# One RWKV-7 and convolution layer on 8 cores: the state stage's recurrence laid out by the parity of the head

## The chip, the cores and the metric

The kernel is one launch on the 8 cores of one Trainium2 chip (two dies of four cores). The time is the device time of the slowest core in microseconds, the median of several runs. Per core there are TensorE (PE, matrix products), VectorE (DVE), ScalarE (ACT), GpSimd (POOL) and SyncE (SP, which issues transfers). SBUF and PSUM have 128 partitions; a PSUM bank holds 512 f32 in each.

## What is computed

A layer on 4096 tokens of 1024 channels: RMSNorm, one input projection, two head groups, one output projection. What the change touches is the recurrence of the first group, 8 heads of 64:

```python
def step(state, inp):
    r_t, w_t, k_t, v_t, kk_t, a_t = inp
    sa = jnp.einsum('bhvk,bhk->bhv', state, -kk_t)
    state = (state * w_t[:, :, None, :]
             + sa[..., None] * (kk_t * a_t)[:, :, None, :]
             + v_t[..., None] * k_t[:, :, None, :])
    y = jnp.einsum('bhvk,bhk->bhv', state, r_t)
    return state, y
...
kk = split_heads(k * k_k[l]).astype(jnp.float32)
kk = kk * lax.rsqrt(jnp.maximum(jnp.sum(kk * kk, axis=-1, keepdims=True), 1e-24))
k = k * (1.0 + (a - 1.0) * k_a[l])
o = wkv7_scan(rh, split_heads(decay), kh, vh, kk, split_heads(a))
```

## The kernel before

Each core owns 512 tokens of the output. Stages follow one another: own projections and the convolution; the **state stage**, in which every core runs the recurrence over all 4096 tokens (it needs k, v and the decay, not r); the y stage for the own tokens, and the output projection. The change is in the state stage (`state_phase`) alone.

The state stage works on 32 tiles of 128 tokens, each of two chunks of 64. A **slot** s does three things at once on neighbouring tiles: e (tile s+1: rates, decays, keys), i (tile s: the triangular inverse) and c (tile s-1: the recurrence proper). The order on every engine is written out by hand; `hook(n)` and `fill(n)`, n from 0 to 11, spread the projections of later tiles over the slot. A unit is 128 channels of 256 tokens, 24 matmuls of 256 columns (f32r); even slots take five units, 120 matmuls, so ten at each `fill`, odd slots four, 96 and eight. In `hook(n)` DVE scales a finished unit (L1118), ACT makes two copies (L851, L852) and POOL mixes neighbouring tokens (L1016 to L1018). In every second slot DVE also computes an inverse root in small steps (`tick`), and PE spreads it ("rs", L1488).

Products of PE go to a ring of six PSUM banks (`Ring`), in the order of `slot_steps`; a bank can be filled again once the step six places earlier was drained. The steps of one slot on PE:

- lora_w, lora_a: rates (64 rows by 128 columns, L1415).
- aa0, aa1: for each chunk and pair of heads, 128x128 weights of BK against A (L1424). A holds each head's 64 channels with zeros on the other head's rows, so one product has all of both heads. DVE takes from it the masked A_Ak (L1158) and L_T (L1159). L_mask carries rho, the key's norm.
- y0, x0, s0, y1, x1, s1: the recurrence for the two chunks, eight heads each (`per_head`, L1343): y = A_Ak with X_V, copied by ACT to Y; x = the inverse with Y, scaled by rho on DVE into X_V (L1183); s = B_K with X_V, added to S on DVE (L1191), scaled by the decay (L1195) back into X_V, and copied by ACT to S (L940). All heads of a chunk lie on one partition half (`mine`), chunk 1 on the lower one.
- bkT0, bkT1, vT: transposes; kk: sums of squares by head, 2 columns (L1444).
- q2, u2, q4, u4, ..., q32, d32: the inverse of the 64x64 unit triangular matrices of 8 heads x 2 chunks by doubling. A level b needs q = L with U (`level_q`, L1356), masked by DVE into Q (L1213), u = U_T with Q (`level_ud`, L1369), added by DVE into U (L1222), and then DVE turns U (transposition, L1230) into U_T. U and Q hold both chunks in one 128-row block with zeros off the diagonal, so a level product is 128x64 weights against 64 columns, eight in number. The last level gives d32 (L1376), added to U_T (L1240).

Thus the slot's head on DVE is: aa steps, first two columns of U_T (L1164, L1165), first turn (L1168), four scans of the decay logs (L1174), then x0 (L1183), on which PE's s0 waits; y1 waits for the state. Form_A (L1253) makes A for the next slot.

## Time and profile before

| | us |
|---|---|
| median of 3 runs | 1675.17 (1671.85 to 1675.97) |
| span of the profiled execution, slowest core | 1671.6 |
| spans of the 8 cores | 1663.3 to 1671.6 |
| PE busy | 1464.9 (88%), 15674 matmuls |
| DVE busy | 1240.9 (74%) |
| ACT busy | 762.1 (46%) |
| POOL busy | 599.6 (36%) |

The 40 slices of the page show PE at nine tenths or more from the 8th slice to the 34th, with a granted clock of nine tenths or more from the 9th on, and DVE at about eight. Busy time is the union of the spans of instructions. A matmul's span holds its way through the array, so consecutive ones overlap; their pace is read from their starts. The page's own chain of work that ended last covers the output stage alone.

### The profile page before, as it was taken

The numbers are of one execution on the slowest core, as the hardware profiler recorded it, in microseconds if no ns is written. First come the engines' busy times: TensorE is split into PE (matmuls) and PEld (weight loads), VectorE is DVE, ScalarE is ACT, GpSimd is POOL, SyncE is SP. The second block draws the span as 40 slices with busy tenths as digits, with TensorE's granted clock in tenths as the row PEclk, the third lists the DMA queues.
The fourth block names the chain that finished last, engine by engine and source line by source line (L and its number), as shares of the span: only waits on it lengthen the run. The fifth ranks groups of instructions, "written<-read, shape, count | busy, mean of one in ns | idle before, by whom it ended". The sixth has DMA issues, their size and how long they took to land. (4 is left out here: it accounts for less than half of the span.)

```text
span 1671.6 us, 38316 instructions; the slowest of 8 cores (1663.3 to 1671.6 us)
## 1 busy us (share of the span) xinstructions
PE 1464.9 (88%) x15674; PEld 1337.0 (80%) x15674; DVE 1240.9 (74%) x2270; ACT 762.1 (46%) x1653; POOL 599.6 (36%) x740
## 2 busy tenths in 40 slices
PE   4687647999999999999999999999999999865958
PEld 3677536899898989889898989889898989764736
DVE  1799844677888888888888888887888887873172
ACT  3222245545555554554555555454555554321141
POOL 1465513534343434434343434434343433301030
PEclk9887666799999999999999999999999999995669
DMA  6311414100000001010000000010000101207411
GB/s 139 101 63 46 139 66 120 52 27 27 27 26 27 27 27 35 27 44 27 27 27 27 27 27 27 27 52 27 27 27 27 39 33 43 83 27 248 144 64 51
DMA packets 55838, 88.80 MB, mean 53 GB/s; under 512 B 29776, under 2 KB 32848, under 8 KB 53616
## 3 DMA queue, kind: packets, MB, share of 16 engines
q1 hardware_dynamic: 55664, 86.35, 16.3%
q8 instruction: 125, 2.05, 0.5%
q14 instruction: 49, 0.40, 0.1%
HBM read 72.69 MB, written 13.65 MB: 52 GB/s over the span
## 5 line engine op out<-in xcount | busy, mean ns | idle before, releaser
L1323 PE MATMUL b_pj<-b_x_hi,b_w_hi 128*128 128x256 f32 x1152 | 341.8, 297 | 32.7 <-DVE b_w_lo L1093 31.7
L1323 PE MATMUL b_pj<-b_x_lo,b_w_hi 128*128 128x256 f32 x1152 | 341.2, 296 | 0.0
L1323 PE MATMUL b_pj<-b_x_hi,b_w_lo 128*128 128x256 f32 x1152 | 340.7, 296 | 0.0
L1323 PEld LDWEIGHTS b_pj<-b_x_hi,b_w_hi 128*128 128x128 f32 x1152 | 222.9, 194 | 41.4 <-issue 26.7
L851 ACT ACTIVATE b_keep<-b_raw,b_mu 128x256 f32<-128x256 f32 x144 | 73.3, 509 | 361.7 <-DVE b_raw L1118 360.4
L1016 POOL COPY b_carry<-b_raw 128x1 f32<-128x1 f32 x144 | 40.1, 278 | 542.0 <-ACT b_raw L852 541.7
L1323 PEld LDWEIGHTS b_pj<-b_x_hi,b_w_lo 128*128 128x128 f32 x1152 | 223.2, 194 | 6.4
L1323 PEld LDWEIGHTS b_pj<-b_x_lo,b_w_hi 128*128 128x128 f32 x1152 | 222.9, 193 | 6.4
L1356 PE MATMUL b_bank<-b_U,b_L_T 128*64 128x64 f32 x2560 | 184.0, 225 | 11.6 <-DVE b_U L1222 9.6
L1356 PEld LDWEIGHTS b_bank<-b_U,b_L_T 128*64 128x64 f32 x2560 | 161.9, 138 | 33.6 <-DVE b_U L1222 13.3
L1230 DVE STREAM_TRANSPOSE b_U_T<-b_U 64x512 f32<-64x512 f32 x256 | 180.7, 706 | 6.0
L1222 DVE TENSOR_TENSOR b_U<-b_U,b_bank 64x256 f32<-64x256 f32 x256 | 106.2, 415 | 85.8 <-PE b_bank L1369 81.8
L1369 PE MATMUL b_bank<-b_Q,b_U_T 128*64 128x64 f32 x2048 | 148.0, 226 | 8.0 <-DVE b_Q L1213 7.8
L1213 DVE TENSOR_TENSOR b_Q<-b_bank,shape_consts_state 64x256 f32<-64x256 f32 x320 | 133.6, 417 | 27.2 <-PE b_bank L1356 21.9
L1369 PEld LDWEIGHTS b_bank<-b_Q,b_U_T 128*64 128x64 f32 x2048 | 130.3, 139 | 26.2 <-DVE b_Q L1213 12.0
L585 PE MATMUL a_pj<-a_x_hi,a_w_hi 128*128 128x272 f32 x320 | 104.3, 326 | 48.7 <-DVE a_raw L539 27.6
L585 PEld LDWEIGHTS a_pj<-a_x_hi,a_w_hi 128*128 128x128 f32 x320 | 71.2, 222 | 51.7 <-issue 51.7
L1174 DVE TENSOR_TENSOR_SCAN b_log_W<-shape_consts_state,b_log_W 128x128 f32<-128x128 f32 x128 | 105.3, 878 | 3.7 <-POOL b_log_W L1045 3.7
L585 PE MATMUL a_pj<-a_x_hi,a_w_lo 128*128 128x272 f32 x320 | 102.0, 319 | 0.0
L585 PE MATMUL a_pj<-a_x_lo,a_w_hi 128*128 128x272 f32 x320 | 101.7, 318 | 0.0
L1049 POOL TENSOR_TENSOR b_k_mod<-b_k_mod,b_mix 128x512 f32<-128x512 f32 x32 | 46.7, 1461 | 135.6 <-ACT b_k_mod L895 135.6
L1017 POOL TENSOR_TENSOR b_mix<-b_raw,b_keep 128x255 f32<-128x255 f32 x144 | 91.6, 636 | 0.0
(203 smaller groups left out, 3150.8 us busy)
## 6 DMA issues: line engine op xcount, KB each, us to landing
b_xT<-in_xT_seen SPq DMA_DIRECT2D x16, 1024.0 KB, 4.9
b_xT<-in_x_seen SPq DMA_DIRECT2D x16, 1024.0 KB, 4.8
...
```

What stands on the lines that cost most here:

```text
L585: last = pe.matmul(pj[b][h][:], w[:, st, kb], x[:, kb, hs], start=kb == 0 and n == 0, stop=kb == KB - 1 and n == 2)
L851: act.activation(keep[:, g % 2], raw[:, g % 2], ACT.Copy, scale=mq[:, o:o + 1])
L1016: pool.tensor_copy(carry[:, m % 2, o:o + 1], past[:, b, RB - 1:RB])
L1017: pool.tensor_tensor(out[:, 1:], past[:, b, 0:RB - 1], keep[:, b, 1:], ADD)
L1049: pool.tensor_tensor(km[:], km[:], mixed_units(U_K, e, NP), MUL).then_inc(km_ready, 1)
L1174: last = v.tensor_tensor_scan(cum[:, p], cst("run"), cum[:, p], 0.0, MUL, ADD)
L1213: last = v.tensor_tensor(Q[mine(ck), :, ck], q, over(cst(f"level{b}")[0:CH], NH), MUL)
L1222: last = v.tensor_tensor(cols, cols, u, ADD)
L1230: last = v.transpose(ut[mine(ck)], U[mine(ck), :, ck])
L1323: last = pe.matmul(pj[g % 2][:], w[:, kb, cs], x[:, m % 2, kb], start=kb == 0 and n == 0, stop=kb == KB - 1 and n == 2)
L1356: last = pe.matmul(by_chunk((f"q{b}", s))[:, h], LT[:, h], even_cols(U[:, h], b), start=True, stop=True)
L1369: last = pe.matmul(by_chunk((f"u{b}", s))[:, h], UT[:, i % 2, h], Q[:, h], start=True, stop=True)
```

## The change

Heads of even number lie on the upper 64 partitions, those of odd number on the lower, for y, x and the state, whatever the chunk; both chunks are columns. A has no zeros. L is made only in 32x32 blocks: the diagonal ones (L_T) and the one off the diagonal in each 64 (L_T_off); A_Ak comes from products of its own (ak0, ak1). The inverse is doubled up to 16 in compact 32x32 blocks, four along the 128 partitions: a level is 32 products of 32x32 against 16 columns, and DVE works on 128 partitions with half or a quarter of the columns. The remaining quarter of each 64 comes from L_T_off (`off_q`, `off_d`); ACT spreads the blocks into inverse_T (by scales of 1 and 0) and copies Q_off. x comes in four banks instead of two. The state S is kept by POOL from the sum T, not copied by ACT; ACT brings rho into the order of heads. S is stored by two transfers instead of one. The ring has 27 or 28 steps a slot instead of 24 or 25. The diff's core (a line of "..." stands for what is left out, removed lines above all, which stand in the listing above; indentation is cut):

```diff
 def slot_steps(s, tiles):
     e, i, c = (0 <= s + 1 < tiles), (0 <= s < tiles), (0 <= s - 1 < tiles)
...
+    steps = [("lora_w", e), ("lora_a", e), ("L", i), ("ak0", i), ("ak1", i), ("y0", c), ("bkT0", i), ("bkT1", i),
+ ("x00", c), ("x01", c), ("kk", e),
+ ("q2", i), ("s0", c), ("u2", i), ("y1", c), ("q4", i), ("x10", c), ("x11", c), ("u4", i), ("q8", i),
+ ("s1", c and s < tiles), ("u8", i), ("q16", i), ("vT", i), ("u16", i), ("q32", i), ("d32", i),
  ("rs", s % 2 and 0 <= (s + 3) // 2 < tiles // 2)]
     return [name for name, there in steps if there]
...
         for m, unit in units_due(s, point):
             keep_unit(m, unit)
...
     if has_e:
         ring.wait_filled(act, ("lora_w", s))
         if e >= 1:
...
     if has_i:
         act.wait_ge(A_ready, i + 1)
+        if i >= 2:
+            ring.wait_filled(act, ("y1", s - 1))
         for ck in range(2):
             for h in range(2):
                 last = act.activation(every_second(AS[mine(ck), i % 2, ck], h),
-                                      A[half(h), :, ck, h], ACT.Copy)
+                                      A[half(h), :, ck], ACT.Copy)
         last.then_inc(AS_ready, 1)
     hook(0)
     if has_i:
...
         act.wait_ge(W_ready, e + 1)
         if e >= 3:
             act.wait_ge(S_ready, 2 * (e - 2))
...
+            act.wait_ge(S_kept, 2 * (e - 2))
+        act.activation(WE[:, e % 3], W[:, :, :, CH], ACT.Copy).then_inc(WE_ready, 1)
+        act.wait_ge(rho_ready, e + 1)
+        if e >= 2:
+            act.wait_ge(L_ready, e - 1)
+        for par in range(2):
+            for ck in range(2):
+                last = act.activation(rhs[half(par), e % 2, ck],
+                                      rho[mine(ck), e % 3].rearrange("p (a two) -> p two a", two=2)[:, par], ACT.Copy)
+        last.then_inc(rhs_ready, 1)
     hook(2)
...
     hook(3)
     if has_c:
         ring.wait_filled(act, ("y1", s))
...
     hook(9)
     if 0 <= s + 2 < tiles:
         lora_tanh(s + 2)
+    if has_i:
+        act.wait_ge(turned, (len(LEVELS) + 1) * (i + 1))
+        if i >= 2:
+            ring.wait_filled(act, ("x11", s - 1))
+        act.activation(IT[:, i % 2, :, 0:QB], UT[:], ACT.Copy, scale=cst("sides")[:, 0:1])
+        act.activation(IT[:, i % 2, :, QB:], UT[:], ACT.Copy, scale=cst("sides")[:, 1:2]).then_inc(diag_ready, 1)
     hook(10)
+    if has_i:
+        ring.wait_filled(act, ("q32", s))
+        for par in range(2):
+            last = act.activation(QO[quad(par, 1)], ring.blocks(("q32", s), QB)[quad(par, 1)], ACT.Copy)
+        ring.drained(last, ("q32", s))
     hook(11)
     if ("rs", s) in ring.at:
         m = (s + 3) // 2
...
         pool.wait_ge(k0_ready, e + 1)
         pool.tensor_tensor(tha[:], tha[:], k0[:], MUL).then_inc(t2_ready, 1)
     hook(1)
+    def keep_state(ck):
+        if c == tiles - 1 and ck == 1:
+            return
+        pool.wait_ge(S_ready, 2 * c + ck + 1)
+        if c >= first_own:
+            pool.wait_ge(state_kept[ck], 2 * 16 * (c - first_own + 1))
+        pool.tensor_tensor(S[:], T[:], bc(WE[:, c % 3, :, ck], HD), MUL).then_inc(S_kept, 1)
     if has_e:
-        pool.wait_ge(rho_ready, e + 1)
+        pool.wait_ge(rhs_ready, e + 1)
         if e >= 1:
             pool.wait_ge(L_ready, e)
-        pool.tensor_tensor(LM[:], over(cst("before"), NH), bc(rho[:, e % 3], CH), MUL).then_inc(LM_ready, 1)
+        pool.tensor_tensor(LM[:], over(cst("sooner"), NH), bc(rhs[:, e % 2].rearrange("p c a -> p (c a)"), QB),
+                           MUL).then_inc(LM_ready, 1)
     hook(2)
+    if has_c:
+        keep_state(0)
     hook(3)
     hook(4)
     hook(5)
...
         next(steps, None)
-    ut = UT[:, i % 2]
     if has_i:
         v.wait_ge(LM_ready, i + 1)
         if i >= 1:
             ring.wait_filled(v, ("q32", s - 1))
+        ring.wait_filled(v, ("L", s))
+        ch.link(v.tensor_tensor(LD[:], halves(("L", s))[:, 0], LM[:], MUL))
+        ch.link(v.tensor_tensor(odd_cols(U0T[:], 1), odd_cols(LD[:], 1), odd_cols(over(cst("pair"), NH), 1), MUL))
+        ch.link(v.tensor_tensor(odd_cols(U0T[:], 1), odd_cols(U0T[:], 1), odd_cols(over(cst("eye"), NH), 1), ADD))
+        v.transpose(U[:], U0T[:]).then_inc(turned, 1)
+        for par in range(2):
+            rows = quad(par, 0)
+            last = v.tensor_tensor(LO[rows], halves(("L", s))[rows, 1],
+                                   bc(rhs[rows, i % 2].rearrange("p c a -> p (c a)"), QB), MUL)
+        ring.drained(last, ("L", s))
+        ring.wait_drained(v, ("L", s))
+        v.sem_inc(L_ready, 1)
         if i >= 2:
             ring.wait_filled(v, ("y1", s - 1))
...
+        for par in range(2):
+            ak = ring.whole((f"ak{par}", s))
+            ring.wait_filled(v, (f"ak{par}", s))
+            for ck in range(2):
+                last = v.tensor_tensor(every_second(AS[half(ck), i % 2, ck], par), ak[half(ck)],
+                                       over(cst("before")[half(ck)], NP), MUL)
+            ring.drained(last, (f"ak{par}", s))
     hook(0)
     if has_e:
         v.wait_ge(aff_ready, e + 1)
...
     def take_x(ck):
...
+        for par in range(2):
+            ring.wait_filled(v, (f"x{ck}{par}", s))
+            ring.drained(v.tensor_tensor(every_second(XV[mine(ck), c % 2, ck], par), ring.whole((f"x{ck}{par}", s))[mine(ck)],
+                                         bc(rho[mine(ck), c % 3].rearrange("p (a two) -> p two a", two=2)[:, par], HD), MUL),
+                         (f"x{ck}{par}", s))
     def take_state(ck):
         if c == tiles - 1 and ck == 1:
             return
         to = mine(1 - ck)
         ring.wait_filled(v, (f"s{ck}", s))
-        ring.drained(v.tensor_tensor(T[to], ring.heads((f"s{ck}", s))[to], S[to], ADD), (f"s{ck}", s))
+        if 2 * c + ck >= 1:
+            v.wait_ge(S_kept, 2 * c + ck)
+        ring.drained(v.tensor_tensor(T[:], ring.whole((f"s{ck}", s)), S[:], ADD), (f"s{ck}", s))
         ring.wait_drained(v, (f"s{ck}", s))
         nxt = XV[to, (c + ck) % 2, 1 - ck]
         wait_kept(v, X_kept[1 - ck], c - 2 + ck)
-        v.tensor_tensor(nxt, T[to], bc(WE[to, c % 3, ck], HD), MUL).then_inc(S_ready, 1)
+        for par in range(2):
+            last = v.tensor_tensor(every_second(nxt, par), T[half(par)], bc(WE[half(par), c % 3, :, ck], HD), MUL)
+        last.then_inc(S_ready, 1)
     hook(1)
     if has_c:
...
     def level_q(b):
         if level_runs(s):
             ring.wait_filled(v, (f"q{b}", s))
...
+            ring.drained(v.tensor_tensor(Q[:], ring.blocks((f"q{b}", s), QB // 2), over(cst(f"level{b}"), NH), MUL),
+                         (f"q{b}", s))
     def level_u(b):
         if level_runs(s):
             ring.wait_filled(v, (f"u{b}", s))
...
+            cols = even_cols(U[:], b)
+            u = ring.blocks((f"u{b}", s), QB // 2).rearrange("p h (n t) -> p h n t", t=b)
+            ring.drained(v.tensor_tensor(cols, cols, u, ADD), (f"u{b}", s))
     def turn(b):
         if level_runs(s):
             ring.wait_drained(v, (f"u{b}", s))
...
+            if b == LEVELS[0] and i >= 1:
+                ring.wait_filled(v, ("d32", s - 1))
+                v.wait_ge(diag_ready, i)
+            v.transpose(UT[:], U[:]).then_inc(turned, 1)
+    def level_d():
         if level_runs(s):
...
+            ring.wait_filled(v, ("d32", s))
+            v.wait_ge(diag_ready, i + 1)
+            for par in range(2):
+                rows = quad(par, 0)
+                last = v.tensor_copy(IT[rows, i % 2, :, QB:], ring.blocks(("d32", s), QB)[rows])
+            ring.drained(last, ("d32", s))
+    def form_A():
         if not has_e:
             return
...
+        v.wait_ge(W_ready, e + 1)
+        v.wait_ge(k0_ready, e + 1)
+        if e >= 1:
+            ring.wait_drained(v, ("ak1", s))
+            v.wait_ge(AS_ready, e)
+        v.tensor_tensor(A[:], chunked(k0[:]), W[:, :, :, 0:CH], MUL).then_inc(A_ready, 1)
     level_q(2)
     if has_c:
...
         if not has_i:
             return
         if b == LEVELS[0]:
-            pe.wait_ge(turned, len(LEVELS) * i + 1)
+            pe.wait_ge(turned, (len(LEVELS) + 1) * i + 1)
         else:
             ring.wait_drained(pe, (f"u{b // 2}", s))
         ring.before_fill(pe, (f"q{b}", s))
...
+        out, cols = ring.blocks((f"q{b}", s), QB // 2), even_cols(U[:], b)
+        for j in range(NH):
+            for n in range(P // QB):
+                rows = slice(n * QB, (n + 1) * QB)
+                last = pe.matmul(out[rows, j], LD[rows, j], cols[rows, j], start=True, stop=True)
         ring.filled(last, (f"q{b}", s))
-    def level_ud(b):
+    def level_u(b):
         if not has_i:
             return
         ring.wait_drained(pe, (f"q{b}", s))
...
+        pe.wait_ge(turned, (len(LEVELS) + 1) * i + 1 + LEVELS.index(b))
+        ring.before_fill(pe, (f"u{b}", s))
+        out, ut = ring.blocks((f"u{b}", s), QB // 2), U0T if b == LEVELS[0] else UT
+        for j in range(NH):
+            for n in range(P // QB):
+                rows = slice(n * QB, (n + 1) * QB)
+                last = pe.matmul(out[rows, j], ut[rows, j], Q[rows, j], start=True, stop=True)
+        ring.filled(last, (f"u{b}", s))
+    def off_q():
+        if not has_i:
+            return
+        ring.wait_drained(pe, (f"u{LEVELS[-1]}", s))
+        ring.wait_drained(pe, ("L", s))
+        ring.before_fill(pe, ("q32", s))
+        out = ring.blocks(("q32", s), QB)
+        for j in range(NH):
+            for par in range(2):
+                last = pe.matmul(out[quad(par, 1), j], LO[quad(par, 0), j], U[quad(par, 0), j], start=True, stop=True)
+        ring.filled(last, ("q32", s))
+    def off_d():
+        if not has_i:
+            return
+        ring.wait_drained(pe, ("q32", s))
+        pe.wait_ge(turned, (len(LEVELS) + 1) * (i + 1))
+        ring.before_fill(pe, ("d32", s))
+        out = ring.blocks(("d32", s), QB)
+        for j in range(NH):
+            for par in range(2):
+                last = pe.matmul(out[quad(par, 0), j], QO[quad(par, 1), j], UT[quad(par, 1), j], start=True, stop=True)
+        ring.filled(last, ("d32", s))
     def form_y(ck):
...
             ring.wait_drained(pe, ("vT", s - 1))
             pe.wait_ge(AS_ready, c + 1)
...
+        out = ring.whole((f"y{ck}", s))
+        per_head(f"y{ck}", lambda h: AS[:, c % 2, ck, h], lambda h: XV[:, c % 2, ck, h], lambda h: out[half(h % 2), h // 2])
     def form_x(ck):
         ring.wait_drained(pe, (f"y{ck}", s))
         ring.wait_drained(pe, ("d32", s - 1))
...
+        for par in range(2):
+            ring.before_fill(pe, (f"x{ck}{par}", s))
+        for p in range(NP):
+            for par in range(2):
+                last = pe.matmul(ring.whole((f"x{ck}{par}", s))[mine(ck), p], IT[half(par), c % 2, ck * NP + p], Y[half(par), ck, p],
+                                 start=True, stop=True)
+                if p == NP - 1:
+                    ring.filled(last, (f"x{ck}{par}", s))
     def form_state(ck):
         if c == tiles - 1 and ck == 1:
             return
...
+        for par in range(2):
+            ring.wait_drained(pe, (f"x{ck}{par}", s))
+        out = ring.whole((f"s{ck}", s))
         per_head(f"s{ck}", lambda h: FB[:, c % 2, ck, h // 2, h % 2 * HD:(h % 2 + 1) * HD],
-                 lambda h: XV[:, c % 2, ck, h], lambda h: out[mine(1 - ck), h])
+                 lambda h: XV[:, c % 2, ck, h], lambda h: out[half(h % 2), h // 2])
     if has_e:
         pe.wait_ge(lora_ready, e + 1)
...
     if has_i:
         pe.wait_ge(A_ready, i + 1)
         pe.wait_ge(BK_ready, i + 1)
+        ring.before_fill(pe, ("L", s))
+        out = halves(("L", s))
         for ck in range(2):
-            ring.before_fill(pe, (f"aa{ck}", s))
             for p in range(NP):
...
+                j = ck * NP + p
+                for par in range(2):
+                    b = BK[half(par), p, (1 + ck) * CH:(2 + ck) * CH]
+                    a = A[half(par), p, ck]
+                    pe.matmul(out[quad(par, 0), :, j], b[:, 0:QB], a, start=True, stop=True)
+                    last = pe.matmul(out[quad(par, 1), 0, j], b[:, QB:], a[:, QB:], start=True, stop=True)
+        ring.filled(last, ("L", s))
+        for par in range(2):
+            ring.before_fill(pe, (f"ak{par}", s))
+        for p in range(NP):
+            for ck in range(2):
+                for par in range(2):
+                    k = BK[half(par), p, 3 * ck * CH:(3 * ck + 1) * CH]
+                    last = pe.matmul(ring.whole((f"ak{par}", s))[half(ck), p], k, A[half(par), p, ck], start=True, stop=True)
+                    if p == NP - 1 and ck == 1:
+                        ring.filled(last, (f"ak{par}", s))
     if has_c:
         form_y(0)
     fill(0)
```

## Rows read from the trace of the kernel before

**Rows 1.** Spans and granted clocks: median of each die.

```profile
die 0 (median of its cores): 1669.5 us, clock 0.924
die 1 (median of its cores): 1666.2 us, clock 0.927
```

**Rows 2.** Busy us (and instructions) by stretch: PE, weight loads, DVE, ACT, POOL; clock, DMA.

```profile
400.00:1400.00 1000.00, 971.60 (x11718) 894.70 (x11718) 818.40 (x1626) 525.16 (x1206) 389.28 (x554) 1.00 0.09 30
1450.00:1500.00 50.00, 36.18 (x531) 32.58 (x530) 40.68 (x74) 10.32 (x19) 0.62 (x1) 0.96 0.16 49
794.40:832.20 37.80, 35.57 (x432) 32.48 (x432) 32.05 (x70) 19.98 (x47) 11.93 (x19) 1.00 0.09 30
```

**Rows 3.** Who waited for whom: PE, 400 to 1400 us; total, times, longest.

```profile
PE b_bank L1343 <- DVE b_X_V L1183: 9.4, 13, 0.8
PE b_bank L1488 <- DVE b_diag L1130: 7.9, 13, 0.6
PE b_bank L1369 <- DVE b_Q L1213: 5.1, 13, 0.4
PE b_bank L1356 <- DVE b_U L1222: 3.3, 13, 0.3
PE b_bank L1376 <- DVE b_Q L1213: 2.8, 13, 0.2
```

**Rows 4.** Groups of matmuls by form: busy us, mean ns of one, idle before.

```profile
L1356 PE MATMUL b_bank<-b_U,b_L_T 128*64 128x64 f32 x2560 | 184.0, 225 | 11.6 <-DVE b_U L1222 9.6 <-DVE b_U L1168 2.0
...
L1424 PE MATMUL b_bank<-b_A,b_BK 128*128 128x128 f32 x512 | 68.1, 288 | 0.0
...
L1415 PE MATMUL b_bank<-b_mix,b_lora_up 64*128 64x128 f32 x512 | 38.3, 291 | 0.0
...
L1444 PE MATMUL b_bank<-shape_consts_state,b_W_inv 128*64 128x2 f32 x512 | 20.5, 201 | 0.6 <-ACT b_W_inv L890 0.6
```

**Rows 5.** PE's timeline of one slot: start us, us, line, names, shapes, count, idle.

```profile
794.28 1.16 PE L1415 MATMUL b_bank<-b_mix,b_lora_up 64*128 64x128 f32 x16
...
795.37 2.05 PE L1424 MATMUL b_bank<-b_A,b_BK 128*128 128x128 f32 x16
...
801.40 1.14 PE L1343 MATMUL b_bank<-b_Y,b_U_T 64*64 64x64 f32 x16
...
802.48 0.63 PE L1444 MATMUL b_bank<-shape_consts_state,b_W_inv 128*64 128x2 f32 x16
...
806.08 1.15 PE L1343 MATMUL b_bank<-b_X_V,b_B_K 128*64 128x64 f32 x16 [0.75 <-DVE b_X_V L1183]
...
807.38 0.28 PE L1323 MATMUL b_pj<-b_x_lo,b_w_hi 128*128 128x256 f32 x1
807.50 0.28 PE L1323 MATMUL b_pj<-b_x_hi,b_w_lo 128*128 128x256 f32 x1
...
830.29 0.69 PE L1376 MATMUL b_bank<-b_U_T,b_Q 64*32 64x32 f32 x32 [0.22 <-DVE b_Q L1213]
...
832.23 1.16 PE L1415 MATMUL b_bank<-b_mix,b_lora_up 64*128 64x128 f32 x16
```

**Rows 6.** Groups of DVE by form.

```profile
L1213 DVE TENSOR_TENSOR b_Q<-b_bank,shape_consts_state 64x256 f32<-64x256 f32 x320 | 133.6, 417 | 27.2 <-PE b_bank L1356 21.9
...
L1118 DVE TENSOR_TENSOR b_raw<-b_pj,b_rs 128x256 f32<-128x256 f32 x144 | 59.8, 416 | 39.5 <-PE b_pj L1323 36.9 <-ACT b_rs L982 1.5
```

**Rows 7.** DVE's timeline at the same slot's head.

```profile
800.45 1.43 DVE L1168 STREAM_TRANSPOSE b_U<-b_U_T 64x512 f32<-64x512 f32 x2
801.81 3.50 DVE L1174 TENSOR_TENSOR_SCAN b_log_W<-shape_consts_state,b_log_W 128x128 f32<-128x128 f32 x4
805.33 0.69 DVE L1183 TENSOR_TENSOR b_X_V<-b_bank,b_rho 64x512 f32<-64x512 f32 x1
```

**Rows 8.** Groups of ACT by form.

```profile
L902 ACT ACTIVATE b_A_Ak<-b_A 64x256 f32<-64x256 f32 x128 | 53.1, 415 | 1.9
```

**Rows 9.** Timeline of the last slot with levels, PE.

```profile
1467.93 1.07 PE L1376 MATMUL b_bank<-b_U_T,b_Q 64*32 64x32 f32 x32 [1.19 <-DVE b_Q L1213]
```

204 lines of the change are left out of this document (60 added, 144 removed).

## The prediction, made before the changed kernel was timed

> **What bounds the kernel now.** First the spans and clocks of all cores [rows 1]: the dies lie within 0.2% of each other, so the shown core stands for the chip. Then the page's 40 slices: PE is at nine tenths or more from the 8th to the 34th, the state stage. The busy times of stretches [rows 2] say it in numbers: of 1000 us in mid-stage PE is busy for 971.6 at a granted clock of 1.00 (its 2.4 GHz level), DVE for 818, ACT for 525, POOL for 389. So time goes away only if PE's own queue gets shorter, or if PE waits less, and it waits little: the list of who waited for whom in those 1000 us gives 9.4, 7.9, 5.1, 3.3 and 2.8 us [rows 3], all behind DVE, 13 times each, once in every second slot.
>
> What PE does in a slot is read from its timeline of one slot [rows 5], with the mean length of one matmul from the groups [rows 4]. It starts with the lora products at 794.28 and comes round to them at 832.23: 37.95 us. A group's "busy" there is the time from its first start to its last end, and ends lag by one matmul's length, so spacing is (length - one matmul) / (count - 1); one f32 matmul of the program counts as two. This gives:
> - 128x64 weights, 64 columns (q, u, y, s): (1.15 - 0.225) / 15 = 0.0617 us each, 16 of them: 0.98 us.
> - 128x128 weights, 128 columns (aa): (2.05 - 0.288) / 15 = 0.117, 16: 1.9 us.
> - 64x32 weights, 32 columns, the two chunks alternating between the halves of the array (d32): (0.69 - 0.20) / 31 = 0.016.
> - 128x64 weights, 2 columns, outputs alternating between partition halves (kk): (0.63 - 0.201) / 15 = 0.0286.
> - 64x128 weights, 128 columns, row halves alternating (lora): (1.16 - 0.291) / 15 = 0.058.
>
> Half the columns of q halve its 61.7 ns to 31; d32 has 16. Lora has half the spacing of aa at the same widths. kk has the weights of q at half q's spacing, although the weights set the pace (2 columns are nothing). So wherever neighbours lie on different halves of the array, by row or by column, two run at once. That is the rule with which I price the change.
>
> **PE, part by part.** The eight level groups (q2 to u16) turn from 16 matmuls of 61.7 ns into 64 of 32x32 weights and 16 columns, four diagonal tiles in turn. A tile's own turn is that of d32's 32-column weights, 2 x 16 = 32 ns. With four at once that is 8 ns each, 0.51 us for a group; with two at once 16 ns, 1.02 us; one after another 32 ns, 2.0 us. No row has four at once. I take 0.51, because all three rows with alternating halves show full overlap; the other two are rivals. Saved: 8 x (0.98 - 0.51) = 3.8 us. q32 becomes 32 matmuls like d32, 0.52 instead of 0.98: 0.46. The two x groups alternate row halves into two banks as lora does: 8 x 0.0617 = 0.49 each, saved 0.98. The four y and s groups alternate output halves as kk does: saved 4 x 0.49 = 1.96. For aa come L (64 matmuls, four column quarters, pace of 64 columns: 16 x 0.059 = 0.95) and ak (32 on four 64x64 tiles: 0.47), plus one more change of group, some 0.1 (x0 starts 1.08 us before kk, its own 16 take 0.98): saved 0.38. Projections, bkT, kk, vT, lora, d32 and rs stay. PE sheds 7.6 us a slot.
>
> The Trainium skill, "TensorE: Matmul & The Clock Gate", Part 3 (packing small matmuls), has tiles of different row and column groups start some 4 ns apart; by that the four-tile case fits into the 32 ns, and the sum would be mine.
>
> **DVE: what of that is lost.** Its operations cost by elements per partition, not by partitions: 64x256 and 128x256 both take 0.42 us [rows 6], 64x512 takes 0.69 [rows 7]; 128 elements are then about 0.28, a turn (transposition) of 256 columns half of 0.71 plus a fixed part, 0.42. Per slot: four q and four u steps 0.84 to 0.28 each, q32's step moves to ACT (0.84), four turns 1.42 to 0.42, the first turn the same, A 1.36 to 0.69, x 1.4 to 1.7, state 2.9 to 2.5, the A_Ak steps 1.4 to 1.7, L's 1.4 to 0.42 + 0.84, the last addition stays. DVE falls from 31 to some 21 us: no longer near a bound. But it sets the slot's head. In order [rows 7]: first turn until 801.8, four scans until 805.33, x until 806.02, and s0 on PE starts at 806.08, after a stall of 0.75: 11.8 us into the slot. After: L is filled at 1.05 + 1.05 + 0.25 = 2.35 from the slot's start; L_T 0.42, pair and eye 0.28 each, turn 0.42 with their links 1.55; LO 0.84; A_Ak four at 0.42, 1.7; scans 3.5; x twice 0.42: s0 can start at 10.8. PE gets there at 9.5 (lora 1.05, L 1.05, ak 0.6, y0 0.6, three fills of nine matmuls at 0.12 with their change 3.4, bkT 1.05, x0 0.6, kk 0.6, q2 0.6) and waits 1.3 us. So the head gives 1.0 instead of the 1.8 that PE sheds ahead of s0.
>
> After s0 PE is ahead alone: 7.6 - 1.8 = 5.8 less work. Old stalls behind DVE's levels (0.4 + 0.3 + 0.2 us, every second slot [rows 3]) go, 0.4 on average; y1 now waits some 0.2 for the state (x at 10.8, rho and one unit 0.8, Q 0.28, state 0.42 + 0.84 + links: 13.2; PE is there at 13.0). From u16 on the chain is U 0.35, turn 0.45, two copies of 128x256 on ACT (0.42 each, [rows 8]), q32's two 0.84: 2.9 with links, beside fill, q32, fill on PE of 2.8: I take 0.1 lost, 1.0 if ACT is late with a projection unit (its keep pair is 1.0). rs may wait longer than its 0.6 of now, as DVE keeps its small steps for fewer places: up to 0.6 in every second slot, taken at zero because DVE has 10 us more room. Three more bank turns a slot are new waits on PE too: each bank is asked for six groups later, some 5 us, zero, and 0.5 if A_Ak's bank is late. Sum: 1.0 + 5.8 + 0.4 - 0.2 - 0.1 = **6.9 us a slot**, bounds 5.4 and 8.2 (no wait at s0); the slot is 31.0.
>
> **ACT and POOL.** ACT loses two copies of the state, the eye copy and three of four W_end copies, and gains four small ones for rho, two for the inverse and two for Q_off: the four big ones cost 0.42 each [rows 8], what goes is about as much, and its 20 us in a slot [rows 2] leave room. The rho copies are a new wait: ACT stands until DVE has made rho (about 11.2), with the projection unit and the copy of y1 queued behind; y1 is filled only at 14: zero. POOL halves L_mask and takes two state products of 128x256. They wait for S_ready in its queue, with mixes, BK and x_lo behind. POOL is busy for 12 us of a slot [rows 2] and none of these is wanted by another engine within several us: zero, up to 1 us if a mix is held back and DVE's next raw step with it. In the last four tiles S goes out in two transfers a chunk, which POOL waits for before it overwrites S; SP's queue has one more issue a chunk, behind which XV's and BK's stand. No copy of that length is on PE's path: zero to 3 us in all. More small instructions reach PE, some 1000 weight loads and matmuls more in a slot: in d32 64 came in 0.5 us, 7.8 ns each, so a queue no faster than that would make a group of 128 at most 1.0 us; this has the price of the second case.
>
> **Sum.** 30 full slots x 6.9 = 207. The last slots have no projections and PE waits for DVE's chain all along [rows 9]; with 5 q, 4 u and 4 turn steps of 0.85, 0.84 and 1.43 cut to 0.28, 0.28 and 0.42 this chain loses 9 to 10 us, with PE's share some 12. Together 219 off the profiled 1671.6: 1452.6. The median of the runs, 1675.17, is 3.6 above that execution, which gives **1456 us**.
>
> **Rivals.** (B) Four tiles go no faster than two, or the queue feeds PE at 7.8 ns an instruction: a group takes 1.02. Seven groups after s0 add 3.6 us a slot (q2's is covered by the wait): 1456 + 30 x 3.6 = 1564. For it: d32 is the densest row there is. (C) The column halves don't overlap when 64 columns stream, as kk with its two can't show: three groups after y0 add 1.5: 1501. Both: 1609. (E) The new waits on ACT at the slot's end or on POOL take 1 us a slot: 1486. (D), the other side: 32x32 tiles run one after another, each at a tile's own turn of 32 ns. A level group then takes 2.0 us against 0.98 before, seven add 10.6 and q2 0.2 over its cover: 1456 + 30 x 10.8 = 1780, slower than before. It decides from the point where the groups eat the 219 us, 7.3 a slot: about 1.55 us a group, 24 ns a matmul. d32, kk and lora speak against it, at two tiles.
> The Trainium skill, "TensorEngine Tiling (Array Packing)", Instruction Overhead, warns of exactly this: about 60 cycles for each matmul however few its columns. At 2.4 GHz this is 25 ns, 1.6 us a group, and an estimate of about 1685 from it; the trace's 16 ns in d32 lies below, so it disagrees for two tiles.
> That the change doesn't shorten PE's queue at all is B and C at once. A granted clock that falls because less of the array works would be slower still; 1450 to 1500 us, without projections, kept 0.96 [rows 2], so I give it a part of D's chance only.
>
> **How the numbers follow.** Forecast 0.50, B 0.18, C 0.15, E 0.05, B and C together 0.04, D with the clock 0.08. A measurement here tells 0.3% from nothing: faster 0.91, same 0.01, slower 0.08. The range runs from 1400 (8.2 us a slot, and some us more in the last ones) to 1570, which takes in C, E and B.
>
> **What would show it.** In a slot of the profile after: level groups of 64 with (length - one) / 63 near 8 ns (B: 16, D: 32); y and s groups near 31 ns (C: 62); s0 waiting 1 to 2 us for DVE's x; DVE busy for two thirds of a 31 us slot; granted clock 1.00. A slot over 33.5 us, or PE waiting long for ACT or POOL, would refute the working.

## The result and the profile after

The changed kernel takes **1632.9 us** (median of 4 runs, 1628.5 to 1639.1) against 1675.6 us for the kernel before: ratio 0.973, 95% interval 0.967 to 0.979. Forecast were 1456 us and a range from 1400 to 1570. The sign came as expected. Here and below, executions in which one die ran slower at a lower clock are left out. Of the 219 us that the sum took off the profiled execution, 42 came: its span is 1629.7 us. The state stage had to be read again from its start.

The core views first: spans and granted clocks of the two dies and of the slowest core, to be read against [rows 1].

```profile
core 1: 1629.7 us, clock 0.849
...
die 0 (median of its cores): 1612.6 us, clock 0.869
die 1 (median of its cores): 1611.4 us, clock 0.862
```

All eight cores run at a lower granted clock than before (0.924 and 0.927 by die), not one die or one core. The busy times of stretches answer to [rows 2]; the columns are the same.

```profile
400.00:1400.00 1000.00, 905.09 (x25226) 820.76 (x25228) 604.73 (x1422) 536.34 (x1312) 412.42 (x630) 0.91 0.10 34
...
1124.20:1157.40 33.20, 30.98 (x934) 28.33 (x931) 21.94 (x47) 19.51 (x48) 17.86 (x26) 1.00 0.11 35
1157.40:1195.40 38.00, 33.40 (x934) 30.28 (x935) 24.54 (x62) 20.84 (x53) 13.64 (x23) 0.91 0.09 31
1160.00:1164.00 4.00, 2.58 (x38) 2.32 (x41) 3.66 (x11) 3.09 (x9) 0.80 (x3) 0.79 0.03 6
1186.00:1192.00 6.00, 6.00 (x139) 5.47 (x137) 2.45 (x7) 3.67 (x12) 0.62 (x1) 0.72 0.01 3
```

In mid-stage PE was busy for 971.6 of 1000 us at a granted clock of 1.00; now it is busy for 905 at 0.91. In this stretch the core's record has the full level and the half one (1.2 GHz) alone, so 0.91 means some 180 us at the half level. The second and third rows are two slots in a row, from kk to kk, the second of them an odd one, with fewer projections: 33.2 us and 38.0 us. The forecast was 31.0. The slow one is the one with less work; PE is idle for 2.4 us more in it, and it lost its clock (0.91).

The list of who waited for whom, for PE in the same 1000 us, answers to [rows 3].

```profile
PE b_bank L1371 <- DVE b_X_V L1216: 32.0, 26, 1.6
PE b_bank L1560 <- DVE b_diag L1162: 24.6, 13, 1.9
PE b_bank L1387 <- DVE b_U L1257: 19.6, 22, 1.1
PE b_bank L1387 <- issue: 10.2, 9, 2.0
PE b_bank L1402 <- issue: 5.9, 6, 2.4
```

The first three are s0 behind x, rs behind the diagonal of the reciprocal norms, and the product of the level q16 behind b_U. Before, the first two stood at 9.4 and 7.9 us, and a level's q behind b_U at 3.3 [rows 3]. "Issue" is time in which PE waited for nothing that the profile shows; the kernel before has none of it in this list.

PE's timeline, of one slot's end and the next one's first half, shows the pace of the groups and the waits together, against [rows 5].

```profile
1143.22 0.73 PE L1387 MATMUL b_bank<-b_U,b_L_T 32*32 32x16 f32 x64 [1.14 <-DVE b_U L1257]
...
1149.70 0.69 PE L1428 MATMUL b_bank<-b_U_T,b_Q_off 32*32 32x32 f32 x32
1150.32 1.16 PE L1473 MATMUL b_bank<-b_mix,b_lora_up 64*128 64x128 f32 x16
...
1153.06 0.69 PE L1371 MATMUL b_bank<-b_X_V,b_A_Ak 128*64 128x64 f32 x16
...
1161.42 0.69 PE L1371 MATMUL b_bank<-b_X_V,b_B_K 128*64 128x64 f32 x16 [1.61 <-DVE b_X_V L1216]
...
1163.81 1.05 PE L1402 MATMUL b_bank<-b_Q,b_U_T_first 32*32 32x16 f32 x64
1164.79 1.10 PE L1371 MATMUL b_bank<-b_X_V,b_A_Ak 128*64 128x64 f32 x16
...
1169.43 0.73 PE L1402 MATMUL b_bank<-b_Q,b_U_T 32*32 32x16 f32 x64
...
1184.98 0.71 PE L1560 MATMUL b_bank<-b_diag,shape_consts_state 128*128 128x128 f32 x4 [1.94 <-DVE b_diag L1162]
1185.63 1.57 PE L1473 MATMUL b_bank<-b_mix,b_lora_up 64*128 64x128 f32 x16
```

A level group takes (0.73 - 0.18) / 63 = 8.7 ns a matmul, where 8 were forecast; y and s (0.69 - 0.24) / 15 = 30 ns, where 31 were; d32 (0.69 - 0.20) / 31 = 16. So **the pace came as predicted in these forms**. Behind the wait of 1.61 us a level group takes 1.05 and y 1.10, and behind that of 1.94 lora takes 1.57 instead of 1.16: there the clock is at its lower level (0.79 and 0.72 in the stretches above).

The "issue" lines are stops in the middle of a group of like products. One of them:

```profile
583.00 0.26 PE L1387 MATMUL b_bank<-b_U,b_L_T 32*32 32x16 f32 x9
584.84 0.65 PE L1387 MATMUL b_bank<-b_U,b_L_T 32*32 32x16 f32 x55 [1.57 <-issue]
```

PE does nine products of a level group, stands for 1.57 us, and does the other 55. There are 18 such stops in the state stage of this core, 18.3 us in all, and none in the kernel before. Their places are fixed in PE's program: behind the 10202nd and the 20431st matmul all eight cores stop for over 1 us. The program of PE has twice as many matmuls as before (31034 against 15674), which points to the supply of its instructions; no experiment tests it.

What PE waited for otherwise is on DVE and POOL. Their timelines around the two waits, first DVE's:

```profile
1139.16 3.36 DVE L1232 TENSOR_TENSOR b_X_V<-b_S_sum,b_W_end 64x256 f32<-64x256 f32 x2
...
1157.25 3.27 DVE L1209 TENSOR_TENSOR_SCAN b_log_W<-shape_consts_state,b_log_W 128x128 f32<-128x128 f32 x4
1160.55 0.77 DVE L1216 TENSOR_TENSOR b_X_V<-b_bank,b_rho 64x256 f32<-64x256 f32 x2
```

and POOL's:

```profile
1137.24 4.57 POOL L1038 TENSOR_TENSOR b_x_lo<-b_xT,b_x_hi 128x2048 fp32r<-128x2048 f32 x1
...
1156.98 1.26 POOL L1065 TENSOR_TENSOR b_k_mod<-b_k_mod,b_mix 128x512 f32<-128x512 f32 x1 [3.07 <-ACT b_k_mod L910]
1158.21 1.40 POOL L1067 TENSOR_TENSOR b_tanh_a<-b_tanh_a,b_k 128x512 f32<-128x512 f32 x1
```

Two state products, both inputs in SBUF, take 3.36 us and end 0.7 us after x_lo. Four scans, both inputs in SBUF, take 3.27 us and end 0.9 us after tanh_a. Two x of the same width as the products, one input in PSUM, take 0.77. The groups of DVE over the stage (busy, mean ns) say the same:

```profile
L1209 DVE TENSOR_TENSOR_SCAN b_log_W<-shape_consts_state,b_log_W 128x128 f32<-128x128 f32 x124 | 102.4, 885 | 1.0
L1232 DVE TENSOR_TENSOR b_X_V<-b_S_sum,b_W_end 64x256 f32<-64x256 f32 x124 | 91.8, 740 | 3.0
L1216 DVE TENSOR_TENSOR b_X_V<-b_bank,b_rho 64x256 f32<-64x256 f32 x124 | 47.0, 418 | 14.8 <-PE b_bank L1449 13.9
```

One product takes 0.42 us alone, but 2.92 us beside x_lo; the mean of 740 ns hides both. A scan's shortest is 0.39 us, its longest 1.52.

**Where the time went, per slot.** From the core's trace, for 25 slots of mid-stage, from kk to kk: PE's idle time, the time lost to the lower level (half of the time at it), and what is left, PE's work at the full clock.

| us per slot | idle | lost to the clock | work at full clock | slot |
|---|---|---|---|---|
| before | 1.05 | 0 | 36.71 | 37.75 |
| after | 3.56 | 3.07 | 29.99 | 36.62 |

PE's work fell by 6.7 us, 2.5 came back as idle time and 3.1 as clock. The 3.56 us are 1.1 for s0, 0.9 for rs, 0.7 for q16 and 0.7 for the stops inside groups. 5.6 us a slot above the forecast 31.0 make 168 us in 30 slots. Behind the last projection the last slots gave 6.9 us instead of 12. Together that is 173 of the 177 us between the forecast span of 1452.6 and the measured one.

### The profile page after: what moved, and what is told of

Read it like the earlier page. It is cut to its first block and busy times, and to the rows that moved or that the text cites. A ratio compares the mean times of both kernels' runs of the same rounds, so it can differ in the third digit from the quotient of the medians.

```text
span 1629.7 us, 69069 instructions; the slowest of 8 cores (1601.9 to 1629.7 us)
## 1 busy us (share of the span) xinstructions
PE 1352.0 (83%) x31034; PEld 1217.5 (75%) x31034; DVE 957.3 (59%) x1981; ACT 752.7 (46%) x1718; POOL 610.2 (37%) x801
## 5 line engine op out<-in xcount | busy, mean ns | idle before, releaser
L1351 PE MATMUL b_pj<-b_x_hi,b_w_hi 128*128 128x256 f32 x1152 | 353.8, 307 | 35.0 <-DVE b_w_lo L1124 34.0
L1351 PE MATMUL b_pj<-b_x_lo,b_w_hi 128*128 128x256 f32 x1152 | 352.3, 306 | 0.0
L1351 PE MATMUL b_pj<-b_x_hi,b_w_lo 128*128 128x256 f32 x1152 | 351.9, 305 | 0.0
L1150 DVE TENSOR_TENSOR b_raw<-b_pj,b_rs 128x256 f32<-128x256 f32 x144 | 60.1, 418 | 123.0 <-PE b_pj L1351 120.9
L1387 PE MATMUL b_bank<-b_U,b_L_T 32*32 32x16 f32 x8192 | 100.5, 184 | 31.9 <-DVE b_U L1257 21.5
L1387 PEld LDWEIGHTS b_bank<-b_U,b_L_T 32*32 32x32 f32 x8192 | 86.9, 111 | 51.9 <-DVE b_U L1257 27.1
L1232 DVE TENSOR_TENSOR b_X_V<-b_S_sum,b_W_end 64x256 f32<-64x256 f32 x126 | 92.6, 735 | 3.0
L1257 DVE TENSOR_TENSOR b_U<-b_U,b_bank 128x128 f32<-128x128 f32 x128 | 36.5, 285 | 95.5 <-PE b_bank L1402 95.3
L1249 DVE TENSOR_TENSOR b_Q<-b_bank,shape_consts_state 128x128 f32<-128x128 f32 x128 | 36.7, 287 | 87.6 <-PE b_bank L1387 85.6
L1402 PE MATMUL b_bank<-b_Q,b_U_T 32*32 32x16 f32 x6144 | 78.7, 185 | 9.2 <-issue 8.8
```

What stands on the lines that cost most here:

```text
L1150: v.tensor_tensor(raw[:, g % 2], pj[g % 2][:], rsb[:, m % 2], MUL).then_inc(raw_ready, 1)
L1232: last = v.tensor_tensor(every_second(nxt, par), T[half(par)], bc(WE[half(par), c % 3, :, ck], HD), MUL)
L1249: ring.drained(v.tensor_tensor(Q[:], ring.blocks((f"q{b}", s), QB // 2), over(cst(f"level{b}"), NH), MUL), (f"q{b}", s))
L1257: ring.drained(v.tensor_tensor(cols, cols, u, ADD), (f"u{b}", s))
L1351: last = pe.matmul(pj[g % 2][:], w[:, kb, cs], x[:, m % 2, kb], start=kb == 0 and n == 0, stop=kb == KB - 1 and n == 2)
L1387: last = pe.matmul(out[rows, j], LD[rows, j], cols[rows, j], start=True, stop=True)
```

## The experiments

Three things are to be told apart. **Theory:** DVE's operations with two inputs in SBUF stand while POOL works; that makes s0 and q16 wait; rs waits because its diagonal comes too late in DVE's order; and behind these waits PE's clock falls, which doubles the price. **Rivals:** the scans and products are simply that long; the clock falls because small tiles use little of the array, whatever the waits; the pace of the tiles isn't what it seems.

"Time at the lower level" below is the sum of a core's clock records at 1.2 GHz that begin between 300 and 1350 us, lowest to highest core. It is 140 to 188 us in the changed kernel, most of it in odd slots, and 0 to 7 in the kernel before (where two cores stand at 0.81 of the full clock for another 42 and 44 us). In the shorter kernels 1350 us lies behind the last projection, so their sums hold slow time of the last slots too.

### More work for PE where it is thin (pad_odd)

```diff
+    def extra(step):
+        for _ in range(2 if s % 2 else 0):
+            pe.matmul(ring[(step, s)][:, 0:RB], whi[:, 0, 0:P], whi[:, 1, 0:RB], start=True, stop=True)
...
     ring.before_fill(pe, ("q32", s))
+    extra("q32")
```

and likewise ahead of the other level groups and d32, ten in all; the results are written over.

> The changed kernel with two needless 128x128 by 256 f32r products ahead of each of the ten groups q2 to d32 in the odd slots (2.4 us more PE work in each of 16 slots, 38 us in all); their output is overwritten. Theory clock: the granted clock falls to half in odd slots because the array does too little there (about 165 us of the state stage stand at half now); with more dense work the half-clock time falls below 60 us and the kernel gets no slower, 1600 to 1635 us, though PE has more to do. Rival waits: the loss lies in PE's waits alone and the clock follows them; then the half-clock time stays over 120 us and the kernel takes about 1665 us.

Measured: 1615.9 us, ratio 0.967 [0.965, 0.970]. PE has some 38 us more to do and the kernel is 17 us faster. The two intervals touch, but each of the four executions is shorter than each of the changed kernel's four. Time at the lower level is 51 to 89 us (expected: below 60), and PE's granted clock in 400 to 1400 us is 0.96 instead of 0.91. The rival (over 120 us, about 1665) falls. So the granted clock answers to PE's work in the odd slots, and what the lost clock costs there is more than the needless work. Whether it was too little work or the idle time isn't told apart here: PE's idle time fell as well, from 3.6 to 3.1 us a slot.

### One cause at a time (scan_first, split_xlo, ticks_only)

scan_first, on POOL: the scans are over before k_mod and tanh_a begin.

```diff
+                    pool.wait_ge(cum_ready, e + 1)
                     pool.wait_ge(t1_ready, e + 1)
                     pool.tensor_tensor(km[:], km[:], mixed_units(U_K, e, NP), MUL).then_inc(km_ready, 1)
```

> The changed kernel with one more wait on POOL: k_mod and tanh_a products (2.7 us) start after DVE's four scans. Theory: the scans take 0.39 us each instead of 0.87, s0's wait for DVE's x (0.7 to 1.6 us a slot) falls to under 0.3: 31 x 1.1 = 34 us less PE idle time, and some of the half-clock time goes with it: 1570 to 1600 us. Rival: scans are slow by themselves: their mean stays at 0.87 and the kernel loses nothing or a little, 1633 to 1640.

split_xlo, on POOL: x_lo in eight operations.

```diff
-                pool.tensor_tensor(xlo[:, m % 2], xt[:], xhi[:, m % 2].bitcast(F32), SUB).then_inc(lo_ready, 1)
+                for kb in range(KB):
+                    last = pool.tensor_tensor(xlo[:, m % 2, kb], xt[:, kb], xhi[:, m % 2, kb].bitcast(F32), SUB)
+                last.then_inc(lo_ready, 1)
```

> The changed kernel with POOL's x_lo subtraction (one instruction of 4.6 us in even slots) in eight of an eighth each. Theory: a DVE instruction with both inputs in SBUF stands while a POOL instruction runs; the two state products (L1232, 0.42 us each when free, up to 2.9 when not) then wait for an eighth at most, their mean falls from 0.73 to about 0.5, PE's wait at q16 in even slots goes from 1.1 to under 0.4 us: 10 to 20 us less, about 1618. Rival: POOL keeps DVE out for as long in all, whatever the pieces: the mean stays over 0.7 and the time at 1633.

ticks_only, on DVE: two more steps of the chain that ends in rs's diagonal ahead of the last hook.

```diff
                 tick()
                 tick()
+                tick()
+                tick()
                 hook(11)
```

> The changed kernel with two more steps of the rsqrt chain ahead of the last hook, and nothing else: the diagonal of the reciprocal norms is made before level_d, not after it. What is to be told apart is how much of all_three's gain (117 us) belongs to this edit alone. Theory (PE's waits and what follows them in the clock, each part for itself): the waits of rs, 26.5 us by sum in the slowest core, go to under 3, the half clock that follows them goes from 140-188 us a core to 115-160, the time is 1585 to 1612. Rival (the wait is only moved: the extra two steps stand in DVE's line ahead of d32's take and the next L): rs's waits fall as well, but those of L, u and s0 rise by as much, and the time stays at 1620 to 1640.

The waits in the table are sums from 300 to 1450 us, the whole stage, from the lists of who waited for whom; q16's is the wait behind b_U.

| kernel | time us | ratio | wait of s0, q16, rs by sum | at the lower level |
|---|---|---|---|---|
| changed | 1632.9 | 0.973 [0.967, 0.979] | 36.3, 21.5, 29.4 | 140 to 188 |
| scan_first | 1569.2 | 0.939 [0.936, 0.943] | 0.9, 18.8, 30.0 | 79 to 130 |
| split_xlo | 1609.5 | 0.963 [0.961, 0.966] | 37.2, 8.1, 29.6 | 116 to 164 |
| ticks_only | 1584.4 | 0.945 [0.940, 0.951] | 40.4, 21.5, 2.9 | 106 to 157 |

Each edit takes away its own wait, or most of it, and leaves the others near what they were. The group of scans in scan_first (busy, mean ns) shows what one costs alone:

```profile
L1210 DVE TENSOR_TENSOR_SCAN b_log_W<-shape_consts_state,b_log_W 128x128 f32<-128x128 f32 x124 | 42.5, 406 | 1.0
```

885 ns have become 406, though nothing about the scan is changed. The time gained is larger than the wait in each case (64 us for 35 in scan_first, 23 for 13 in split_xlo, 49 for 27 in ticks_only). The rest is about what the clock gave back: in scan_first some 60 us less at the lower level, worth half of that. For ticks_only its rival, a wait that only moves, falls; s0's rises by 4 us. The times of scan_first and ticks_only lie 1 us below the ranges expected, that of split_xlo 9 us below its "about 1618".

### The three together, and then more work (all_three, all3_pad)

all_three has the three edits above; all3_pad adds one needless product ahead of each of the ten groups in odd slots.

> Both edits above, and DVE's small steps for the inverse root drawn two places earlier, so that rs doesn't wait for them behind level_d (1.9 us in every second slot now). Theory waits: q16, s0 and rs no longer wait, 15 + 34 + 25 us of PE idle time less, 1540 to 1570 us; if the clock falls because of idle PE time, the half-clock time falls below 80 us as well and the time may come to 1500 to 1540. Rival clock: the half-clock time stays over 120 us, since denser slots still hold as little array work, and the time stays over 1570.

> The kernel with all three edits, and one needless 128x128 by 256 product ahead of each of the groups q2 to d32 in odd slots: 1.2 us more PE work in each of 16 slots, 19 us in all. Theory: with the waits gone about 110 us of the state stage still stand at half clock, for want of array work; denser PE work takes this below 60 us and wins back more than the 19 us: 1495 to 1512. Rival: what is left of the half clock doesn't answer to a little more work: over 90 us at half, and 1520 to 1535.

Measured: 1515.5 us, ratio 0.906 [0.903, 0.908]; and 1517.3 us, 0.907 [0.904, 0.909]. The three are worth 117 us together; alone they gave 64, 23 and 49, so they add up to what they give together within some 20 us. The time of all_three lies in the range for a clock that follows idle time (1500 to 1540), but its time at the lower level, 102 to 130 us, is not under the 80 expected with it: most of it belongs to the last slots. In mid-stage, over 25 slots, the mean of the eight cores is 140 us at the lower level in the changed kernel and 31 in all_three. A slot there takes 33.2 us on the slowest core: 1.7 idle, 1.0 lost to the clock, 30.5 of work.

What PE still waits for in all_three is mostly none of the waits that the edits aim at. Its list from 300 to 1450 us:

```profile
PE b_bank L1407 <- issue: 14.6, 19, 3.3
PE b_bank L1392 <- issue: 14.4, 12, 2.5
PE b_bank L1392 <- DVE b_U L1260: 8.5, 15, 1.0
```

With the other groups the stops come to 36 of the 53 us of PE's idle time in the stage, against 18 of 105 in the changed kernel. They are the largest wait left.

all3_pad is no faster: time at the lower level falls to 82 to 113 us (in mid-stage from 31 to 17 us), and the added 19 us eat what that gives back. Neither of its expectations holds: the 110 us for which the padding was made stood mostly in the last slots.

### The same two edits in the kernel before (before_fix)

> The kernel before, with POOL's k_mod and tanh_a after the scans and x_lo in eight pieces. Theory: the same blocking is in the kernel before (scans 0.87 us on average, 0.37 at best), but there PE's work covers it: only s0's stall in odd slots goes (10 us) and a little of the others, 1655 to 1667 against 1672. Rival: the kernel before had as much to gain from these edits as the changed one (118 us with rs): under 1620.

scan_first's and split_xlo's edits in the kernel before give 1654.3 us, ratio 0.989 [0.987, 0.991], some 18 us, where 5 to 17 were expected. The scans, from the groups of the kernel before and of this one:

```profile
L1174 DVE TENSOR_TENSOR_SCAN b_log_W<-shape_consts_state,b_log_W 128x128 f32<-128x128 f32 x124 | 103.9, 893 | 0.0
```

```profile
L1177 DVE TENSOR_TENSOR_SCAN b_log_W<-shape_consts_state,b_log_W 128x128 f32<-128x128 f32 x124 | 41.0, 386 | 0.0
```

So the 3.50 us for four scans in [rows 7] were already a standing of 0.5 us each behind POOL. It cost the kernel before little, as PE's longer work lay over most of it. The change took that cover away: alone the two edits gave 64 and 23 us there, and all_three gains 69 us over ticks_only by them.

### Is the pace what it seems (serial_tiles, same_half)

serial_tiles exchanges the two loops of the level groups, so that one tile does its eight products in a row:

```diff
-                    for j in range(NH):
-                        for n in range(P // QB):
+                    for n in range(P // QB):
+                        for j in range(NH):
```

> The changed kernel with the loops of the eight level groups exchanged: all eight products of one 32x32 tile, then the next tile. Theory: tiles overlap only when neighbours in the queue lie on different ones; one tile's own turn is some 32 ns, so the spacing goes from 8.7 to about 32 ns, a group from 0.66 to 2.1 us, and the kernel takes 1633 + 31 x (7 x 1.4) = about 1930 us at the clock of now. Rival: PE picks work for free tiles over the whole group whatever the order: 8.7 ns and 1633.

Measured: 1975.7 us, ratio 1.181 [1.176, 1.187], slower than before. One of its level groups, from PE's timeline:

```profile
700.41 1.89 PE L1387 MATMUL b_bank<-b_U,b_L_T 32*32 32x16 f32 x64
```

(1.89 - 0.18) / 63 = 27 ns against 8.7 with the same matmuls in another order. So tiles overlap here where neighbours in the queue lie on different ones, and not over the whole of a group. This is rival D's mechanism, and it is worse than its price of 1780: PE's longer groups cover the waits (s0's fall to 4.7 us), but the granted clock in 400 to 1400 us is 0.83. Over 25 slots PE is idle for 1.06 us a slot, as in the kernel before (1.05), and 7.9 us a slot are lost to the clock, all in odd slots; the stops inside groups are gone. So waits can't be the only thing that lowers the clock, and the rival "little of the array at work" holds here, beside the theory. The Trainium skill, "TensorEngine Tiling (Array Packing)", Instruction Overhead, has about 60 cycles for each matmul, 25 ns at 2.4 GHz: the 27 ns of a tile that repeats agree with it, the 8.7 ns of tiles in turn do not.

same_half does the even heads of y and s first, then the odd ones, so that neighbours use the same output half:

```diff
-                    for h in range(NH):
+                    for h in (*range(0, NH, 2), *range(1, NH, 2)):
```

> The changed kernel with the order of heads in y and s changed: even heads first, so that neighbours lie on the same column half. Theory: spacing of y and s 61.7 instead of 30.9 ns, four groups 0.49 us longer each, y0's part covered by s0's wait: 31 x 1.5 = 45 us, 1670 to 1680. Rival: PE's waits behind DVE and the clock take most of it: under 1650.

Measured: 1645.4 us, ratio 0.984 [0.981, 0.987], 12 us slower than the changed kernel. Two of its groups, y and x:

```profile
727.33 0.97 PE L1371 MATMUL b_bank<-b_X_V,b_A_Ak 128*64 128x64 f32 x16
730.08 0.68 PE L1449 MATMUL b_bank<-b_Y,b_inverse_T 64*64 64x64 f32 x16
```

y is at (0.97 - 0.24) / 15 = 49 ns instead of 30, but not at the 62 of before. 0.28 us in each of four groups would be 34 us in 30 slots if PE bound; a third of it shows, as its rival had it (under 1650). That the waits cover the rest is likely: s0's and q16's are shorter by 9 us together. PE no longer bounds this kernel alone.

### Length of a POOL operation, or its place (all3_bk, all3_late, late_whole)

all3_bk is all_three with POOL's BK in pieces of one pair of heads as well:

```diff
-                    pool.tensor_tensor(as4[:, :, 1:3], chunked(tha[:]), chunked(Wi[:]), MUL)
+                    for p in range(NP):
+                        pool.tensor_tensor(as4[:, p, 1:3], chunked(tha[:])[:, p], chunked(Wi[:])[:, p], MUL)
```

and so for the second product.

> all_three with the two products that make BK on POOL in pairs of heads (8 instructions of 4th size instead of 2). Theory (DVE's products with both inputs in SBUF stand until the POOL operation beside them ends, so its length is the price): the state product's longest goes from about 1.5 us to under 1.0, PE's wait for b_U at q16 from 21.7 us by sum to 12 or less, the time to 1495 to 1510. Rival (the standing is by POOL's total work, not by the length of one operation, and more instructions add their starts): the waits of q16 and u stay within 3 us of all_three's 34, and the time stays at 1512 to 1525.

Measured: 1530.4 us, ratio 0.915 [0.910, 0.921], slower than all_three and outside both ranges. The theory as it stood fell: the state product's mean rose from 532 to 689 ns. (The 21.7 and 34 us that the expectation takes from all_three hold the stops inside groups; only 8.5 us of them stood behind b_U.) DVE's and POOL's timelines at the longest one:

```profile
586.13 5.20 DVE L1238 TENSOR_TENSOR b_X_V<-b_S_sum,b_W_end 64x256 f32<-64x256 f32 x2
```

```profile
585.05 5.56 POOL L1039 TENSOR_TENSOR b_x_lo<-b_xT,b_x_hi 128x256 fp32r<-128x256 f32 x8
```

One product stood for 4.76 us, through six pieces of x_lo with no gap between them, longer than beside the unsplit operation. BK in pieces takes POOL more time (115 us instead of 79 in the stage), so x_lo lies later against the product; that this is why they meet so badly is likely, not shown. What is shown is that pieces don't let DVE in at every seam.

all3_late moves x_lo, in its eight pieces, behind POOL's second state product; late_whole does so with x_lo whole.

```diff
-                m = (s + 4) // 2
-                if s % 2 == 0 and 0 <= m < blocks:
-                    low(m)
                 hook(7)
                 if has_c:
                     keep_state(1)
+                m = (s + 4) // 2
+                if s % 2 == 0 and 0 <= m < blocks:
+                    low(m)
```

> all_three with x_lo made after POOL's second state product and not before it (still in eight pieces). Theory: x_lo then lies beside DVE's takes from PSUM and no longer beside the second state product of even slots, q16's wait in even slots falls, and the time goes to 1500 to 1512. Rival: the place is of no account once it is in pieces, 1512 to 1520; or x_lo is now late for the projections of its block, PE waits for it, and the time is over 1525.

> all3_late with x_lo whole again (one operation of 4.56 us, after POOL's second state product). all3_bk has shown one state product that stood 4.76 us through six pieces of x_lo in a row, so it is open whether pieces help at all or only the place does. Theory (the place decides: beside x_lo DVE now has takes from PSUM, which don't stand): the state product's mean stays under 480 ns (447 in all3_late), q16's wait stays near 19 us by sum, the time is 1495 to 1520. Rival (wherever x_lo lies whole, some product of DVE with both inputs in SBUF, form_A or the state product, stands up to 4 us beside it): the product's longest or form_A's is 2 us or more, u's or q16's waits rise by 10 us and the time is 1525 to 1550.

all3_late: 1506.5 us, ratio 0.902 [0.896, 0.908]. The product's mean falls to 447 ns and PE's idle time from 1.7 to 1.4 us a slot, but the interval overlaps all_three's [0.903, 0.908]: a gain is not shown. It is the best version measured, with all_three. late_whole: 1559.1 us, 0.931 [0.928, 0.934]; its rival held, and the time is 9 us over the rival's range. DVE's groups there, and its timeline with POOL's at one x_lo:

```profile
L1287 DVE TENSOR_TENSOR b_A<-b_k,b_W 128x512 f32<-128x512 f32 x32 | 78.0, 2438 | 0.3 <-issue 0.3
L1233 DVE TENSOR_TENSOR b_X_V<-b_S_sum,b_W_end 64x256 f32<-64x256 f32 x126 | 58.6, 465 | 3.0
```

```profile
744.24 0.29 DVE L1250 TENSOR_TENSOR b_Q<-b_bank,shape_consts_state 128x128 f32<-128x128 f32 x1 [1.27 <-PE b_bank L1390]
744.45 5.04 DVE L1287 TENSOR_TENSOR b_A<-b_k,b_W 128x512 f32<-128x512 f32 x1
```

```profile
744.38 4.57 POOL L1038 TENSOR_TENSOR b_x_lo<-b_xT,b_x_hi 128x2048 fp32r<-128x2048 f32 x1
```

The state product is free (465 ns), but A, 0.68 us alone, now stands until x_lo ends: 5.04 us, with the steps on b_U queued behind it. For that PE waits at q32, which had no such wait before:

```profile
PE b_bank L1418 <- DVE b_U L1258: 19.9, 14, 2.1
```

The level's Q, which reads PSUM, took its 0.29 us. So with x_lo whole the place decides which operation stands, and in pieces at this place it costs 53 us less: what must be kept apart is a long POOL operation and any DVE operation with two inputs in SBUF.

## Why the prediction missed

**Right: PE's queue.** "8 ns each, 0.51 us for a group" measured 8.7 ns; y, s and x 30 ns, d32 16 ns, L and ak as priced. Rivals B (four tiles no faster than two) and C (column halves don't overlap) fell by these rows, and serial_tiles and same_half show that it is the order of the neighbours that gives the overlap. Of 7.6 us a slot 6.7 came, 0.9 less. From start to start a level group takes 0.66 us against 1.08 before, 0.42 less and not 0.47, which is 0.4 of it in eight groups; the rest isn't taken apart.

**Right in size, wrong in what it is: s0's wait.** "s0 can start at 10.8", a wait of 1.3 us, came as 1.2 on average (32.0 us in 26). But "scans 3.5" was taken for the scans' own cost. It was four scans of 0.4 us with 1.9 us of standing behind POOL, as scan_first and before_fix show. What was priced as a fixed cost was the largest single gain of the edits tried, 64 us.

**Failed: "zero, up to 1 us" for POOL.** The question put to POOL was who waits for its results. It was not asked which DVE operation shares its time. The state product, with both inputs in SBUF as before the change, took up to 1.8 us there (0.68 alone) and up to 2.9 here (0.42 alone), and PE waits for q16 behind it: 19.6 us in 22 times, 0.7 a slot. split_xlo takes away over half of it. The Trainium skill, "SBUF — State Buffer", Who interferes with whom, says that a VectorE instruction with two SBUF inputs contends with a GpSimd instruction that reads SBUF, through ports that it calls an exclusive lock, and that one with at most one SBUF input, outside the two-port modes, doesn't. The traces agree: 0.39 against 1.52 us for the scan, 0.42 against 2.92 for the product, 0.42 throughout for x. By that rule [rows 7] could have been read before the run: half of the scans' 0.88 us was not theirs.

**Failed: rs "taken at zero because DVE has 10 us more room".** Room on average isn't room in the order. The diagonal is made by small steps at fixed places of DVE's program, and two too few of these come before level_d, so it stands behind a step that waits for PE. The bound given, up to 0.6 more in every second slot, was half of what came: 1.9 us against 0.6 before. ticks_only gives 49 us for two lines.

**Failed: the count of instructions, priced as a pace only.** The "some 1000 weight loads and matmuls more in a slot" were given the price of a queue at 7.8 ns an instruction (rival B). The queue is faster than that: 8.7 ns for a matmul with its load. What came instead are stops inside groups, 0.7 us a slot, a term that the sum doesn't have. Their cause stays open.

**Failed: "granted clock 1.00".** The forecast allowed a falling clock "a part of D's chance only", by one stretch of 50 us that kept 0.96 [rows 2]. That stretch had no 32x32 tiles, and it had a chain of DVE rather than a packed queue. After, the state stage has 0.91 and the last slots, from 1404 to 1455 us, 0.57. This is the largest term of the miss: 3.1 us a slot. pad_odd shows that it answers to how much PE does: more work there made the kernel faster. scan_first shows that it answers to waits: with s0's gone it loses 1.3 us a slot to the clock and not 2.8 (means of the eight cores). What it wants exactly stays open: behind waits of 1 to 2 us it falls, mostly in slots with fewer projections, but serial_tiles has it at 0.83 with next to no waits.

As a sum of its own terms: PE's work was forecast at -7.6 us a slot and came at -6.7, waits at +0.7 and came at +2.5, clock at 0 and came at +3.1. The forecast had named the sign: "a slot over 33.5 us" was to refute the working, and the odd slots are at 35.5 to 43 us, the even ones at 31.8 to 37.
